# In the SSD scan, the inputs weighed by the decay to the chunk's end on ScalarE instead of GpSimd and VectorE

### What is the reference?

```python
def ssd_scan(xh, dt, a, bm, cm, h0):
    ...
    cum = jnp.cumsum(dt * a, axis=2)
    ...
    xdt = xh * dt[..., None]
    y_diag = jnp.einsum('bcgeij,bcjgep->bcigep', cb[:, :, :, None] * decay, xdt)
    decay_end = jnp.exp(cum[:, :, -1:] - cum)
    states = jnp.einsum('bcjgn,bcjgep->bcgepn', bm, xdt * decay_end[..., None])
    chunk_decay = jnp.exp(cum[:, :, -1])

    def step(h, inp):
        dec, st = inp
        return dec[..., None, None] * h + st, h
    ...
```

### What does the change do?

ScalarE now weighs all eight heads of a step from the SBUF copy, one activation of 64 columns for each head with the head's decay as its scale, right behind the copy and ahead of the exponentials. GpSimd's `weigh_first`, VectorE's `weigh` and the semaphore `ready` are gone. `front` of a step waits for ScalarE's copy of the step before (`taken`) instead of VectorE's weighing, and the carry matmul waits for `weighed` alone.

```diff
-            def weigh_first(v):                      # GpSimd
-                g, k, _ = where(v)
-                pool.wait_ge(taken, v + 1)
-                if v >= 2:
-                    pool.wait_ge(carried, v - 1)
-                pool.tensor_tensor(xend[:, v % 2, 0:BY_POOL], xt[:, v % 2, 0:BY_POOL],
-                                   wend[:, k, g * HPG:g * HPG + BY_POOL].unsqueeze(2).broadcast_to([P, BY_POOL, HEAD_P]),
-                                   ALU.mult).then_inc(weighed, 1)
...
                 if v + 1 < STEPS:
-                    weigh_first(v + 1)
                     mix(v + 1)
...
                 if v:                                # TensorE, front
-                    pe.wait_ge(ready, v)
+                    pe.wait_ge(taken, v)
...
-                pe.wait_ge(ready, v + 1)
                 pe.wait_ge(weighed, v + 1)
...
+            def weigh_first(v):                      # ScalarE
+                g, k, _ = where(v)
+                act.wait_ge(taken, v + 1)
+                if v >= 2:
+                    act.wait_ge(carried, v - 1)
+                for e in range(HPG):
+                    ins = act.activation(xend[:, v % 2, e, :], xt[:, v % 2, e, :], ACT.Copy,
+                                         scale=wend[:, k, g * HPG + e:g * HPG + e + 1])
+                ins.then_inc(weighed, 1)
...
             for v in range(STEPS):
                 if v + 1 < STEPS:
                     take_front(v + 1)
+                    weigh_first(v + 1)
                     decays(v + 1)
...
-            def weigh(v):                            # VectorE
-
-                dve.wait_ge(taken, v + 1)
-                dve.tensor_tensor(xend[:, v % 2, BY_POOL:HPG], px[:, BY_POOL:HPG], of_heads(wend, v, BY_POOL),
-                                  ALU.mult).then_inc(ready, 1)
...
                     read_state(v)
-                    if v + 1 < STEPS:
-                        weigh(v + 1)
                 take_in(v)
```

More of the change, by code:

```diff
@@ L867, in scan @@
     STACK = 4 * DEC
-    BY_POOL = HPG // 2
     with ExitStack() as ctx:
@@ L905, in scan @@
         pt, po = (t[:].rearrange("p a b -> p (a b)").rearrange("p (j n) -> p j n", j=XC) for t in (pyd, pyo))
-        exped, fronted, taken, ready, mixed_up = (s.sem("sc_" + x) for x in (
-            "exped", "fronted", "taken", "ready", "mixed_up"))
+        exped, fronted, taken, mixed_up = (s.sem("sc_" + x) for x in ("exped", "fronted", "taken", "mixed_up"))
         carried, multiplied, scaled, y_done, state_done = (s.sem("sc_" + x) for x in (
@@ L1017, in mix @@
                     [P, HPG, P]), ALU.mult).then_inc(mixed_up, 1)
-            weigh_first(0)
             select(0)
@@ L1149, in _ @@
             take_front(0)
+            weigh_first(0)
             decays(0)
@@ L1245, in _ @@
                 if v == 0:
-                    weigh(0)
                     step(0)
                     read_state(0)
-                    weigh(1)
                 else:
```

### Where does the old version spend its time?

How to read it: one execution, slowest core, us unless ns; L and a number is a source line. 1 busy time by engine, 2 the same in 40 slices (tenths; PEclk the granted TensorE clock), 3 DMA queues, 4 the chain that set the end, 5 groups by cost and what they waited for, 6 DMA issues and landing times. The chain is left out here.

```text
span 1704.9 us, 33399 instructions
## 1 busy us (share of the span) xinstructions
PE 1618.9 (95%) x13064; PEld 1486.9 (87%) x13064; DVE 964.9 (57%) x1489; ACT 691.6 (41%) x1349; POOL 674.9 (40%) x360
## 2 busy tenths in 40 slices
PE   7999998889999999799999999999999999999999
PEld 7999996658999997466667999978899999999999
DVE  7667768997211652377763265532255688888100
ACT  5434337876312332255554334333323344344211
POOL 3334445994443332055544320022244344444443
PEclk9999998998999999889999999999999999999999
DMA  4222225662224543050004235445333222222233
GB/s 168 87 78 93 90 98 201 205 198 100 99 86 153 162 141 140 16 183 27 0 1 161 103 103 220 145 148 212 123 107 129 79 94 86 97 88 86 90 90 119
DMA packets 62848, 196.37 MB, mean 115 GB/s; under 512 B 7748, under 2 KB 20548, under 8 KB 59332
## 3 DMA queue, kind: packets, MB, share of 16 engines
q1 hardware_dynamic: 61588, 193.58, 33.3%
q10 hardware_dynamic: 1168, 1.53, 0.3%
HBM read 173.95 MB, written 22.14 MB: 115 GB/s over the span
## 5 line engine op out<-in xcount | busy, mean ns | idle before, releaser
L271 POOL TENSOR_TENSOR mm_ring<-mm_raw,mm_ring 128x1024 fp32r<-128x1024 f32 x153 | 377.5, 2468 | 682.1 <-ACT mm_ring L244 544.0
L244 ACT CAST mm_ring<-mm_raw 128x1024 fp32r<-128x1024 f32 x160 | 167.7, 1049 | 487.5 <-PE up_pp L283 228.8
L283 PE MATMUL up_pp<-h,mm_ring 128*128 128x260 f32 x2112 | 254.5, 283 | 2.6 <-DVE h L3194 2.0
L283 PEld LDWEIGHTS up_pp<-h,mm_ring 128*128 128x128 f32 x2112 | 254.0, 188 | 3.0 <-issue 3.0
L283 PE MATMUL ssd_pp<-h,ssd_ring 128*128 128x260 f32 x1680 | 204.2, 284 | 1.5 <-POOL ssd_ring L271 1.5
L283 PEld LDWEIGHTS ssd_pp<-h,ssd_ring 128*128 128x128 f32 x1680 | 203.5, 190 | 1.7 <-issue 1.7
L271 POOL TENSOR_TENSOR ssd_ring<-mixed,ssd_ring 128x1024 fp32r<-128x1024 f32 x40 | 97.5, 2439 | 147.4 <-ACT ssd_ring L244 139.3
L283 PE MATMUL up_pp<-act_t,mm_ring 128*128 128x260 f32 x1056 | 127.2, 282 | 2.7 <-POOL mm_ring L271 2.7
L283 PEld LDWEIGHTS up_pp<-act_t,mm_ring 128*128 128x128 f32 x1056 | 126.9, 188 | 2.9 <-issue 2.9
L283 PE MATMUL nq_pp<-h,mm_ring 128*128 128x260 f32 x960 | 119.9, 285 | 1.5 <-DVE nq_swapped L1515 1.5
L283 PEld LDWEIGHTS nq_pp<-h,mm_ring 128*128 128x128 f32 x960 | 117.1, 188 | 2.4 <-DVE nq_swapped L1515 1.7
(11 more groups left out here) (451 smaller groups left out, 2889.7 us busy)
## 6 DMA issues: line engine op xcount, KB each, us to landing
mm_raw<-in_w_up SPq DMA_DIRECT2D x44, 512.0 KB, 3.6
mixed<-in_w_ssd SPq DMA_DIRECT2D x40, 512.0 KB, 3.2
mem_ring<-in_mem_kv SPq DMA_DIRECT2D x16, 1024.0 KB, 5.7
mm_raw<-in_w_ssd_merge SPq DMA_DIRECT2D x24, 512.0 KB, 3.3
mm_raw<-in_w_mkv_qm SPq DMA_DIRECT2D x24, 512.0 KB, 3.3
mm_raw<-in_w_qk SPq DMA_DIRECT2D x20, 512.0 KB, 3.4
sc_seg<-cum_rows SPq DMA_DIRECT2D x16, 512.0 KB, 5.9
mixed<-in_ssd_state SPq DMA_DIRECT2D x16, 512.0 KB, 4.8
```

Source lines behind the costliest of these rows:

```text
L244: act.copy(self.ring[:, b % 2, 0], self.raw[:, b % 2]).then_inc(self.high, 1)
L271: pool.tensor_tensor(self.ring[:, u, 1], self.raw[:, u], self.ring[:, u, 0].bitcast(F32), ALU.subtract).then_inc(self.low, 1)
L283: last = pe.matmul(out(n), self.ring[:, b % 2, wn, k], x[:, xn, chunk + k, part], start=start and k == 0 and wn + xn == 0, stop=stop and k ...
```

### How fast was the old version?

| what | value |
|---|---|
| time, median of 3 runs | 1709.38 us (1704.48 to 1713.64) |
| the profiled execution's own time | 1706.67 us |
| its span | 1704.9 us |
| PE busy | 1618.9 us (95%) |
| VectorE (DVE) busy | 964.9 us (57%) |
| ScalarE (ACT) busy | 691.6 us (41%) |
| GpSimd (POOL) busy | 674.9 us (40%) |
| mean granted TensorE clock | 0.98 |

### What happened to the run time?

The edit hardly moved the run time (+0.5%).

The changed kernel takes 1717.5 us (median, 1716.3 to 1722.1) against 1707.3 us for the kernel before in the same comparison (medians of nine runs each): a ratio of 1.005, with a 95% interval of 1.0038 to 1.0062, or about 10 us more. The profiled execution took 1717.22 us.

A forecast was written before the change was run, and what follows sets the result against it. ScalarE was to become the scan's limit: 5.55 us occupied plus 2.0 us for eight activations, about 7.6 us a step against 6.83. Over 15 or 16 steps that adds some 11 us, giving 1720 us, range 1711 to 1728.

The forecast's parts named there:

- ScalarE's room: In the scan, ScalarE was taken to be occupied 5.55 us of a 6.83 us step, its idle time holding 1.3 us.
- The price of a small activation: On ScalarE in the scan, each 64-column activation was estimated at 0.25 us, so eight a step at 2.0 us.
- The step: In the scan, ScalarE would need 5.55 + 2.0 = 7.55 us, about 7.6 with a hand-over, against 6.83.
- The sum: Over the scan, 0.7 to 0.8 us for each of 15 or 16 steps, some 11 us, delaying the next stage equally.
- VectorE's and GpSimd's relief: In each scan step, 0.42 us off VectorE and 0.61 us off GpSimd would become idle time and buy nothing.
- VectorE sets the pace: In the scan before the change, VectorE's weighing waited only 0.1 us in four steps, so VectorE set the 6.83 us step.
- The other side: In the scan, 64-column activations at 0.15 us: ScalarE needs 6.8 us, up to 0.42 us gained a step, kernel near 1704 us.

### Why was the prediction right?

The main cause of the 10 us: the eight activations of 64 columns occupy ScalarE for 1.92 us a step, which is more than the idle time it had in the scan, so ScalarE, which had waited for others, became the engine that sets the step. A step of the scan went from 6.99 us (6.42 in each fourth) to 7.47, with ScalarE never idle, and 8.3 in each fourth. With one activation of 512 columns for all heads (which leaves out the decays of all heads but the first), in the same place and with the same waits, the weighing took 0.72 us and the kernel 1706.1 us; with eight it took 1717.5 us.

Point by point:

- *ScalarE's room.* The prediction read that ScalarE was occupied for 5.55 us of a step of 6.83. Right: in the changed kernel the work it had before still adds up to 5.55 us (7.47 less 1.92). With four of the eight activations on it (GpSimd's heads or VectorE's heads), about 1 us more, the kernel took 1708.7 and 1706.6 us, no difference from before that can be measured; with all eight it crossed the line. The loss starts where the idle time ends and isn't in proportion to the work moved: half of the 10 us would have been a ratio of 1.003, and the intervals end at 1.0026 and 1.0008.
- *The price of a small activation.* It was estimated at 0.25 us, 2.0 us for eight, from the fade on 128 columns and the slope of the two copies. The trace shows 1.92 us, 0.24 each from start to start, and 0.333 us for one by itself. ScalarE's fade of the decoding states, the same operation on twice the columns, is 0.386 us, so half the columns save 0.05 us. The Trainium skill, page "ScalarE: Activation LUTs", section "What ACT_TABLE_LOAD costs", gives 280 ns plus 0.833 ns a column with one operand of one value per partition, less an overlap of 93 ns back to back. Estimated from that page: 333 ns for 64 columns and 240 ns from start to start, 707 ns for 512; the traces agree within 15 ns, with 333, 240 and 722 ns.
- *The step.* 7.55 to 7.6 us were forecast; it is 7.47. Without the long steps the fifteen steps would be 15 x 7.47 = 112.05 us against 102.62 before, 9.4 us more, where the prediction said some 11.
- *What it didn't see.* Four of the steps are 0.84 to 0.88 us longer, 3.4 us in all (8.31 + 8.32 + 8.32 + 8.35 less 4 x 7.47). In the one followed here TensorE, which now waits for ScalarE's results (through VectorE), stood idle for 1.6 us up to 314 us; its granted clock then fell to 0.50, the 1.2 GHz level, and the transposes that ScalarE copies next came late. The Trainium skill, page "TensorE: Matmul & The Clock Gate", section "Part 1: The HAM clock gate", says that the idle state is half rate and that activity releases it; the trace agrees, with 0.50 behind the idle time and 0.99 from 322 us on, after matmuls without a break. The clock is not the main cause: in the other steps ScalarE waits for nothing, so a faster TensorE couldn't shorten them, and the steps in which the clock also fell to 0.50 without making ScalarE wait (at 302, 333 and 363 us) took 7.46 and 7.47 us like the rest. In the middle of the scan the clock is at 1.00 when one activation does the weighing, so the falls may be a consequence of the longer step; that is not shown.
- *The sum.* That 11 us came so close to the measured 10 is partly luck, as two things that the prediction left out cancel. The scan grew by 13.1 us, 2 more than forecast, as the long steps outweighed a step that was 0.1 us shorter than forecast; and part of that came back behind it. The next stage started 12.2 us late, its first group of matmuls was 11.5 us late at its end (448.4 us against 436.9), and the span ended 10.5 us late. What gave those 2.6 us back was not tried.
- *VectorE's and GpSimd's relief.* Forecast as idle time, and so it is: VectorE waits 3.1 us in about four steps for ScalarE's fade, where it had next to no idle time before. But the prediction's "VectorE sets the pace" left out how close the others were. VectorE did have no idle time before, but with its half alone moved to ScalarE a step fell by 0.11 us on average, where the weighing had held VectorE for 0.34 from start to start. Two of four steps were then GpSimd's, without a gap at 6.76 us, and each fourth was ScalarE's own, at 6.50. With both engines relieved and ScalarE's part cheap (the single activation) the step fell by 0.33, to 6.66 us.
- *The other side.* For a faster kernel the prediction needed a 64-column activation at half the price of the 128-column one, 0.15 us. It costs 0.24.

Two other explanations fell besides the clock. With the weighing moved behind the exponentials, so that these and GpSimd's product no longer wait for it, the kernel took 1718.4 us: the place in ScalarE's order doesn't matter, only the sum. And the new waits (ScalarE on its own copy, TensorE's banks released by ScalarE) are all there in the kernel with one activation, which loses nothing.

### What carries over to other kernels?

In a pipeline whose engines are all nearly full, count for each the time from start to start that it is occupied in a step, and the idle time left; here a move was free up to that idle time and cost in full beyond it (1.92 us of work against 1.44 us of room made the step 0.48 us longer). Price a small activation by a measured one of the same kind and nearly the same size, not by its columns: eight of 64 columns cost 1.92 us where one of 512 costs 0.72. If a scale differs from head to head so that eight are needed, moving only as many as the idle time holds cost nothing here, but it won nothing that could be measured either, as another engine stood right behind the one that was relieved.

### What did the runs show of the hardware that was not expected?

TensorE's clock was lowest where ScalarE sets the step: in the middle of the scan (300 to 340 us) the mean granted clock was 0.83 in the changed kernel and 0.85 with the weighing behind the exponentials, against 1.00 in the kernel before, with VectorE's heads alone on ScalarE, and with the single activation. But it was 0.92 with GpSimd's heads alone on ScalarE (in the slowest of that kernel's executions), where ScalarE still had idle time, so one is not shown to cause the other. The length of one idle stretch of TensorE does not decide it: in the kernel before the clock stayed at full speed behind 1.04 us of idle time (up to 330.50), and in the changed one it was at 0.50 from about 332.3 us, behind 0.81 us (up to 329.86). The start of the scan differs too: its first 35 us had a mean clock of 0.82 before and 0.73 with the single activation, whose first three steps were 3.3 us longer for it or along with it; which of the two was not told apart.
